# A sparse-attention stage with scores from unnormalized keys, and its inputs in four transfers

### What is the reference?

```python
def dsa_mla(h, ...):                      # h = rmsnorm(x)
    proj = h @ w_in
    c_q, c_kv, k_idx, w_idx = split(proj)  # 256, 128, 64, 8 columns
    c_q, c_kv, k_idx = rmsnorm of each
    q_idx = (c_q @ w_qidx).reshape(S, 8, 64) * 64 ** -0.5
    score = einsum('qh,qhs->qs', w_idx * 8 ** -0.5, relu(einsum('qhd,sd->qhs', q_idx, k_idx)))
    idx = top_k(where(causal, score, -inf), 128)
    q_lat = einsum('shd,chd->shc', (c_q @ w_uq).reshape(S, 16, 64), w_uk) * 64 ** -0.5
    p = softmax(q_lat . c_kv[idx] + rel_bias[bucket])       # 16 heads
    return (einsum('qhc,chd->qhd', p . c_kv[idx], w_uv)) @ w_o

x = x + dsa_mla(rmsnorm(x)); x = x + sqrelu_mlp(rmsnorm(x))         # layer 0
x = x + conformer_conv(rmsnorm(x)); x = x + sqrelu_mlp(rmsnorm(x))  # layer 1
out = rmsnorm(x)                          # SEQ 512, D_MODEL 1024, D_FF 4096, all float32
```

### Which lines change?

The input features and weights become one tensor, sent in four transfers of two feature tiles. Index keys and queries are projected with features on the partitions, so that no transpose is needed, and the scores are taken from unnormalized keys in four banks; the key norms' reciprocal roots (by pow on GpSimd) are spread over the rows by a matmul and multiplied into the summed scores. The query norm drops out of the ranking and scales the logits on their way out of PSUM. The key latents are projected after the scores. Weighted values are made transposed, a pair of heads at once in two column tiles, and the inverse sums are transposed instead of the outputs. In the products of w_o and the MLPs of layer 0, own rows and halo rows take turns by four chunks (by two tiles in w_o) instead of within a chunk. Here is the core of it:

```diff
-X_PARTS = ((0, 1), (1, 2), (2, 4), (4, 6), (6, 7), (7, 8))
+X_PARTS = ((0, 2), (2, 4), (4, 6), (6, 8))
+SCORE_BANKS, LATENT_BANKS = (6, 7, 0, 1), (1, 0, 4, 3)
...
-                sp.dma_start(xkT[:, first:end, :], keys_t[:, first:end, :]).then_inc(x_in[i], 16)
-                sp.dma_start(win[:, first:end, :], w_in[:, first:end, :]).then_inc(x_in[i], 16)
+                sp.dma_start(xin[:, first:end, :], first_in[:, first:end, :]).then_inc(x_in[i], 16)
...
+            def inverse_root(dst, v, y, t, steps):
...
+                link(pool.tensor_tensor(y, v, exponent[:, 0:v.shape[1]], ALU.pow))
...
-            for k in range(KT + 1):
-
-                if k < KT:
-                    pe.wait_ge(win_rdy, k + 1)
-                    for b in range(KB):
-                        last = pe.matmul(ps[:, b, 0:KV_COLS], xkT[:, k, P * b:P * b + P], win[:, k, 0:KV_COLS], start=k == 0,
-                                         stop=k == KT - 1)
...
+            def latent_keys(b, k):
+                return pe.matmul(ps[:, 5, P * b:P * b + P], xkT[:, k, P * b:P * b + P], win[:, k, Q_COLS:W_IN], start=k == 0,
+                                 stop=k == KT - 1)
+
+            for k in range(KT):
+                pe.wait_ge(win_rdy, k + 1)
+                for n in range(2):
+                    last = pe.matmul(ps[:, 2 + n, 0:ROWS], win[:, k, KW_COLS + P * n:KW_COLS + P * n + P],
+                                     own_keys(k), start=k == 0, stop=k == KT - 1)
...
+                for half in range(2):
+                    last = pe.matmul(ps[0:KW_COLS, half, 0:256], win[:, k, 0:KW_COLS], xkT[:, k, 256 * half:256 * half + 256],
+                                     start=k == 0, stop=k == KT - 1)
...
+                pe.matmul(ps[0:ROWS, SCORE_BANKS[h % 4], :], qiT[half, h // 2, :], kidT[half, :], start=True, stop=True).then_inc(
+                    sc_mm, 1)
...
+                        r = pe.matmul(ps[0:ROWS, 6, P * part:P * part + P], ones[:, 0:ROWS], rdiag[:, part, :], start=True, stop=True)
...
+            dve.tensor_tensor(score, score, ps[0:ROWS, 6, :], ALU.mult).then_inc(scaled, 1)
...
+                act.activation(lg[:, h, :], ps[0:ROWS, 6 + h % 2, :], ACT.Copy, scale=r5[0:ROWS, 4:5]).then_inc(lg_rdy, 1)
...
                 for k in range(KB):
-                    last = pe.matmul(ps[0:ROWS, 2 + pair % 2, D_HEAD * e:D_HEAD * e + D_HEAD], pT[:, e, ROWS * k:ROWS * k + ROWS],
-                                     val[:, k, D_HEAD * h:D_HEAD * h + D_HEAD], start=k == 0, stop=k == KB - 1)
+                    for e in range(2):
+                        h = 2 * pair + e
+                        last = pe.matmul(ps[D_HEAD * e:D_HEAD * e + D_HEAD, 2 + pair % 2, 0:ROWS],
+                                         val[:, k, D_HEAD * h:D_HEAD * h + D_HEAD], pT[:, h % 4, ROWS * k:ROWS * k + ROWS],
+                                         start=k == 0, stop=k == KB - 1)
...
+            def product(first_chunk, own, halo, own_bank, halo_bank, first, last, halo_first=False, second_half=0):
...
                 def own_rows():
...
+                    for part in range(4):
...
                 def halo_rows():
...
+                    for part in range(4):
```

More of the change, by code:

```diff
@@ L66 @@
 V_HALO, V_ALL = V_PW1 + 2 * KT, V_PW1 + 2 * KT + 1
+SCORE_BANKS, LATENT_BANKS = (6, 7, 0, 1), (1, 0, 4, 3)
+VALUE_ORDER = tuple((kb, part) for part in range(2) for kb in range(KB))
 UNITS, BATCH, ACT_BATCHES, ACT_PLACES = 4, 4, 3, 6
@@ L75, with program @@
 HALF = KT // 2
-PAUSES = {"first inputs": 8, "projection norms": 9, "key latents": 4, "index queries": 2, "exponentials": 8,
+PAUSES = {"first inputs": 8, "exponentials": 8,
           "first probabilities": 3, "deviations": 5, "gated rows": 14, "second pointwise sums": 8,
           "attention's sums": 6, "first MLP's sums": 4}
-def program(nc, keys_t, own_x, causal, first_gain, vectors, w_in, rel_bias, buckets, w_qidx, w_uq, w_uk, w_uv,
+def program(nc, first_in, own_x, causal, first_gain, vectors, rel_bias, buckets, w_qidx, w_uq, w_uk, w_uv,
             b_pw2, norm_final, weights, out):
@@ L154, in program @@
         y = sc[0:OWN, 3584:4608]
[L156 to L157 removed]
+        ss5, ms5, v5, r5, y5, t5 = (small[:, 5 * i:5 * i + 5] for i in range(6))
+        ksum, v4, r4, y4, t4 = (small[:, 128 + 4 * i:132 + 4 * i] for i in range(5))
+        exponent, v10 = small[:, 32:37], small[:, 148:149]
         wsc = small[0:ROWS, 40:48]
         m8 = small[0:ROWS, 48:56]
[L160 removed]
+        rmax, nmax, sums = (small[0:ROWS, 56 + 16 * i:72 + 16 * i] for i in range(3))
+        rsum = tiles(sc[0:ROWS, 704:960], P)
         ms, rr = [small[0:ROWS, 120 + i:121 + i] for i in range(4)], [small[0:ROWS, 124 + i:125 + i] for i in range(4)]
@@ L225, in slot_free @@
             elif c >= EARLY:
[L227 removed]
+                sp.wait_ge(kT_mm, 1)
                 sp.wait_ge(bias_added, HEADS)
@@ L320, in _ @@
[L320 to L337, removed]
+            act.wait_ge(gain_in, 16)
@@ new lines, in _ @@
+            act.wait_ge(cq_mm, 1)
+            for n in range(2):
+                act.activation(cqT[:, n, :], ps[:, 2 + n, 0:ROWS], ACT.Copy, scale=gain[:, G_QN + n:G_QN + n + 1]).then_inc(
+                    cqT_rdy, 1)
+            act.wait_ge(kid_mm, 2)
+            for half in range(2):
+                act.activation(kidT[IDX_DIM * half:IDX_DIM * half + IDX_DIM, 256:512], ps[0:IDX_DIM, 1, 0:256], ACT.Copy).then_inc(
+                    kid_rdy, 1)
+            newest = ps[IDX_DIM:KW_COLS, 1, 255:256]
@@ new lines, in _ @@
+                if h == 4:
+                    act.wait_ge(r4_rdy, 1)
+                    for b in range(KB):
+                        act.activation(rdiag[:, b, :], ident[:, :], ACT.Copy, scale=r4[:, b:b + 1]).then_inc(rdiag_rdy, 1)
+            act.activation(tiles(cqsq, ROWS), ps[:, 2:4, 0:ROWS], ACT.Square, scale=D_CQ ** -0.5).then_inc(cqsq_rdy, 1)
+            act.wait_ge(ones_rdy, 2)
+            act.wait_ge(xo_in, 16)
+            act.activation(junk[0:ROWS, :], x[:, :], ACT.Square, scale=D ** -0.5, accum_out=ss5[0:ROWS, 4:5]).then_inc(stat_rdy, 1)
@@ new lines, in _, with queries @@
+            act.wait_ge(cqsum_mm, 1)
+            act.activation(ms5[0:ROWS, 4:5], ps[0:ROWS, 2, 216:217], ACT.Copy).then_inc(stat_rdy, 1)
+            act.wait_ge(ckv_mm, 1)
+            for b in range(KB):
+                act.activation(kvsq[:, b, :], ps[:, 5, P * b:P * b + P], ACT.Square, scale=D_CKV ** -0.5,
+                               accum_out=ms5[:, b:b + 1]).then_inc(stat_rdy, 1)
+            def queries(n):
+                act.wait_ge(qh_mm, n + 1)
+                act.activation(qhT[:, 4 * n:4 * n + 4, :].rearrange("p k n -> p (k n)"), ps[:, 4 - n, 0:4 * ROWS], ACT.Copy,
+                               scale=D_HEAD ** -0.5).then_inc(qh_rdy, 1)
@@ L344, in _ @@
             queries(0)
             queries(1)
[L347 to L353, removed]
             latents = qlT.rearrange("p (g m e) n -> p g e m n", m=4, e=2)
+            act.wait_ge(r5_rdy, 1)
+            for b in range(KB):
+                act.activation(ckv[:, b, :], ps[:, 5, P * b:P * b + P], ACT.Copy, scale=r5[:, b:b + 1]).then_inc(ckv_rdy, 1)
@@ L355, in _ @@
             for n in range(4):
                 act.wait_ge(ql_mm, n + 1)
-                act.activation(latents[:, n % 2, n // 2], tiles(ps[:, (1, 4, 5, 0)[n], 0:4 * ROWS], ROWS),
+                act.activation(latents[:, n % 2, n // 2], tiles(ps[:, LATENT_BANKS[n], 0:4 * ROWS], ROWS),
                                ACT.Copy).then_inc(ql_rdy, 1)
-            take_values(2, 3)
-            load_table(ACT.Exp)
+            act.wait_ge(kT_mm, 1)
+            act.wait_ge(vec_in, 16)
+            act.activation(ckvT, ps[:, 7, :], ACT.Copy, scale=col(V_KVN)).then_inc(kT_rdy, 1)
@@ L361, in _, with take_values @@
+            def take_values(first):
+                for i in range(first, first + KB):
+                    kb, part = VALUE_ORDER[i]
+                    act.wait_ge(val_mm, i + 1)
+                    act.activation(val[:, kb, 512 * part:512 * part + 512], ps[:, 2 + i % 2, :], ACT.Copy).then_inc(val_rdy, 1)
             for h in range(HEADS):
+                if h == HEADS // 2:
+                    take_values(0)
                 if h == HEADS - 4:
-                    take_values(*range(4, 2 * KB))
+                    take_values(KB)
@@ L372, in _ @@
                 h = t - 2
-                if 0 <= h < HEADS:
+                if h >= 0:
                     act.wait_ge(pt_mm, h + 1)
[L375 to L382, removed]
+                    if h >= 4:
+                        act.wait_ge(pv_mm, h // 2 - 1)
+                    act.activation(pT[:, h % 4, :], ps[:, h % 2, 0:KB * ROWS], ACT.Copy).then_inc(pt_rdy, 1)
             def norm_stat(n, rows):
@@ new lines, in _ @@
+            dve.wait_ge(kid_mm, 1)
+            for half in range(2):
```

(160 more changed lines are left out.)

298 lines of the change are left out of this document (141 added, 157 removed).

### Where does the old version spend its time?

How to read it: one execution, slowest core, us unless ns; L and a number is a source line. 1 busy time by engine, 2 the same in 40 slices (tenths; PEclk the granted TensorE clock), 3 DMA queues, 4 the chain that set the end, 5 groups by cost and what they waited for, 6 DMA issues and landing times.

```text
span 331.0 us, 5415 instructions; the slowest of 8 cores (325.9 to 331.0 us)
## 1 busy us (share of the span) xinstructions
PE 313.7 (95%) x2256; PEld 158.5 (48%) x2256; DVE 105.7 (32%) x269; ACT 113.2 (34%) x307; POOL 21.7 (7%) x31
## 2 busy tenths in 40 slices
PE   6899898999999999999999999999989999999990
PEld 6788285238664433343333335765556433333320
DVE  1225589993521500000000006386974200000005
ACT  2363427669761110220021002386858101101202
POOL 1460000741000000000000000000000000000000
PEclk9999769999999999999999999999999999999997
DMA  6996999935835699999999999999995799999801
GB/s 160 324 293 181 261 300 340 352 125 174 335 127 171 213 314 314 339 353 350 338 348 337 353 345 334 291 345 347 347 343 236 231 311 337 351 344 347 365 1 32
DMA packets 16202, 93.55 MB, mean 283 GB/s; under 512 B 1857, under 2 KB 4081, under 8 KB 5810
## 3 DMA queue, kind: packets, MB, share of 16 engines
q1 hardware_dynamic: 15938, 93.16, 84.6%
q10 hardware_dynamic: 240, 0.05, 0.1%
HBM read 92.92 MB, written 0.28 MB: 282 GB/s over the span
## 4 chain that ended last, share of the span: by engine, by line
PE 82%; ACT 7%; DVE 5%; DMA 3%; issue 2%; SPq 1%; DVEq 0%
PE ps L867 42%; PE ps L875 12%; PE ps L850 4%; ACT attn_b L448 4%; PE ps L859 3%; DMA ring<-w_in 3%; PE ps L798 2%; PE ps L767 2%; PE ps L817 2%; PE ps L758 2%; PE ps L832 2%; PE ps L1069 2%; PE ps L971 1%; PE ps L902 1%; PE ps L840 1%
## 5 line engine op out<-in xcount | busy, mean ns | idle before, releaser
L867 PE MATMUL ps<-ring,sc 128*64 128x512 f32 (+1 forms) x448 | 90.1, 538 | 0.3 <-DVE sc L609 0.3
L867 PE MATMUL ps<-ring,attn_b 128*64 128x512 f32 x256 | 58.0, 598 | 0.0
L867 PEld LDWEIGHTS ps<-ring,sc 128*64 128x64 f32 x448 | 29.7, 136 | 46.6 <-issue 41.0
L395 ACT ACTIVATE attn_b<-ps 128x512 f32<-128x512 f32 x8 | 4.8, 598 | 85.3 <-PE ps L867 85.3
L867 PEld LDWEIGHTS ps<-ring,attn_b 128*64 128x64 f32 x256 | 17.1, 136 | 32.9 <-issue 32.9
L621 DVE SCALAR_TENSOR_TENSOR x<-ps,small,x 32x256 f32<-32x256 f32 x4 | 1.9, 481 | 88.6 <-PE ps L875 88.6
L875 PE MATMUL ps<-ring,sc 128*32 128x256 f32 (+1 forms) x576 | 28.6, 335 | 0.2 <-issue 0.2
L448 ACT ACTIVATE attn_b<-sc,vec 128x64 f32<-128x64 f32 x96 | 24.4, 342 | 3.6 <-DVE sc L655 3.6
L875 PEld LDWEIGHTS ps<-ring,sc 128*32 128x32 f32 x576 | 15.7, 109 | 16.3 <-issue 11.7
L758 PE MATMUL ps<-ones 128*128 128x128 f32 x142 | 20.1, 297 | 1.8 <-POOL ident L268 1.7
L758 PEld LDWEIGHTS ps<-ones 128*128 128x128 f32 x142 | 18.5, 207 | 5.0 <-issue 2.9
(11 more groups left out here) (156 smaller groups left out, 321.6 us busy)
## 6 DMA issues: line engine op xcount, KB each, us to landing
ring<-weights SPq DMA_DIRECT2D x80, 1024.0 KB, 22.5
ring<-reversed_bias SPq DMA_DIRECT2D x1, 1344.0 KB, 8.6
ring<-keys_t SPq DMA_DIRECT2D x4, 256.0 KB, 7.6
ring<-keys_t SPq DMA_DIRECT2D x2, 512.0 KB, 8.9
ring<-w_uq SPq DMA_DIRECT2D x1, 1024.0 KB, 14.1
ring<-w_in SPq DMA_DIRECT2D x4, 228.0 KB, 8.9
ring<-w_in SPq DMA_DIRECT2D x2, 456.0 KB, 9.6
ring<-w_qidx SPq DMA_DIRECT2D x1, 512.0 KB, 12.1
```

What stands on the lines that cost most here:

```text
L867: mm = pe.matmul(ps[OWN * half:OWN * half + OWN, bank, 0:n], side, w[:, n * half:n * half + n], start=first, stop=last)
```

### What were the times without the change?

| | before |
|---|---|
| measured time, median of 3 | 330.64 us |
| the profiled execution's own time | 332.8 us |
| span of its slowest core | 331.0 us |
| TensorE busy | 313.7 us (95%) |
| VectorE, ScalarE, GpSimd busy | 105.7, 113.2, 21.7 us |
| chain that ended last, by engine | PE 82%, ACT 7%, DVE 5%, DMA 3% |
| DMA | 93.55 MB, mean 283 GB/s |
| attention stage | to about 110 us of the span |

### Did it help?

Change in run time: +6.0%.

The changed kernel took 350.69 us (median of 4, 349.91 to 355.54) against 330.72 us for the kernel before: 1.0599 times as long, 95% interval 1.056 to 1.0639. The forecast was 322. Which executions the ratio keeps matters here: it drops those in which only one die is held back, and the two that it keeps of the changed kernel (350.87 and 349.91 us) have a pair of cores held back on each die.

The account below looks back on a forecast made before the run. The prediction took TensorE's matmuls to set the end, with ScalarE's copies and the weights' DMA as rival limits. It summed 330.6 - 2.7 - 3.5 - 2.3 = 322.1 and predicted 322 us, range 316.5 to 328.5.

Parts of the forecast that it names:

- Time taken from TensorE's order of work passes through to the end: From last inputs to final sums the chain stays almost wholly on TensorE's matmuls, so time taken from its order shortens the kernel.
- a falling clock as the way to a slower time: Larger input parts starve TensorE, half speed from projections to logits, late slots hold the weights: about 338 us; chance slower 0.03.
- Inputs 3.5 us earlier: Input loading: about 4 MB in 7.7 KB rows should land by about 16 us, where the last pair was used at 19.46.
- 2.7 us saved up to the last logit: Early stage through the logits: the last logit ends near 71.5 us instead of 74.2.
- Tail, 3.5 us saved: Attention tail: per head pair, two value groups of 0.65 us become one of 0.9; with a shorter drain, 3.5 us.
- First MLP, 2.3 us saved: First MLP: half as many changes of matmul shape between feature tiles save about 2.3 us.
- The sum, 322 us: Whole kernel: 330.6 less savings of 2.7, 3.5 and 2.3 gives 322.1 us.

### Why was the prediction wrong?

**The main cause of the measured 350.7 us is the clock of whole pairs of cores.** In the profiled execution cores 0, 1, 6 and 7 ran at 0.81 of full speed from about 89 us, in the attention tail, to about 248 us, in the convolution, and ended at 348.4 to 348.9 us; cores 2, 3 and 5 kept theirs and ended at 321.2 to 322.9. The same MLP pass takes 8.63 us on a slowed core and 7.09 on one that is not, the inverse of 0.81. 26 us lie between the cores, and the metric is the slowest. The changed kernel, timed again on another chip, took 330.10 and 330.98 us in two executions without such a pair, 350.09 with one pair and 381.96 with four cores held back; there the kernel before took 331.35 to 335.14 in six executions and 354.4 in a seventh with a pair held back. So the loss isn't in the amount of work.

**What the change does to the clock is half settled.** In the first measurement and on that second chip together the changed kernel had an execution of 349 us or more in 6 of 8, the kernel before in 2 of 11 (354.4 and 379.73 us; the clocks of the latter were not seen). With the early stage alone or the regrouped MLP alone it was 0 of 4 each, on the chip where the changed kernel had 2 of 4 and the kernel before 1 of 7; so few executions don't tell them apart. Which part makes it frequent, or whether it takes their sum, stays open: the tail alone was only timed on a chip that lowers every kernel's clock. The traces point no single way. In the changed kernel the onset at 88 to 89 us lies in the new tail. But with the new tail alone no core fell to 0.81 between 85 and 110 us, and it came in the first MLP, at 112 to 117 us. With the old tail and the regrouped MLP cores 0 to 3 were at 0.81 in the MLP's first passes, and with the new tail and the MLP's old order they kept 1.00 there on the same chip, yet were at 0.81 on another.

Point by point:

- *Time taken from TensorE's order of work passes through to the end.* This is the step that failed. It holds at a given clock; the sum had no term for the slowest core being granted less of it, and that term was 26 us (348.9 - 322.9). That the change makes such a loss more frequent is likely by the counts above and not shown. The forecast did name a falling clock as the way to a slower time, but as half speed after a starved TensorE, between projections and logits. What came was 0.81, after no idle time, and later. The Trainium skill's page "TensorE: Matmul & The Clock Gate", section "Seeing it yourself", has a peak-current limiter that takes a die to 13/16 of the clock while its cores run dense matmuls; 13/16 is 0.8125, and the trace's 0.81 agrees. The page has the whole die go down together, with a third busy core. Here cores 0 and 1 went down while 2 and 3 of the same die stayed at 1.00 with the same work, and the measurement decides.
- *Inputs 3.5 us earlier.* Mis-sized: the last pair is used at 18.39 us on core 2 where the forecast's core had it at 19.46, 1.1 us; core by core it is 0.6 to 2.8 us. The forecast let the queue move 345 GB/s; between 10 and 20 us core 2 got 326, against 298 before. The first tiles even come 2 us later (8.14 instead of 6.13), two of them in one transfer.
- *2.7 us saved up to the last logit.* Wrong in two ways. The 74.2 us of before was read on its slowest core, which had itself lost clock (0.63 from 40 to 50 us); on core 0 the last logits end at 71.4. After, on core 2, which never saw 0.81, they end at 73.75, so 2.3 us are lost, not 2.7 saved. And the column sums, eight one-column matmuls in 2.4 us (four of them new), are followed by half clock on seven of eight cores; scores that took 1.89 us take 3.42. Core 3, which kept its clock there, ends its last logits at 71.98 us, so at most 1.8 us are the clock's, and without them nothing would be saved either. The change also leaves out 15 filler matmuls in this stage, and no run tells their absence from the sums as the reason. With only the early stage changed the kernel took 337.53 us against 333.67, 1.3% more.
- *Tail, 3.5 us saved.* Right: from the last logit to the attention's last partial sum core 0 needed 33.1 us before (71.4 to 104.5), and core 2 needs 29.2 after (73.75 to 102.99). A pair's values take 0.81 us instead of twice 0.65, which over eight pairs is 3.9. With the new tail alone the kernel took 345.35 us where before took 348.49.
- *First MLP, 2.3 us saved.* Right in the rows: sixteen feature tiles take 21.15 us instead of 21.76, 2.4 us over 64. The kernel with that alone took 328.32 us against 333.67, 1.4% less by the ratio (0.9861); the two medians are 5.3 us apart, and the rows don't explain the rest.
- *The sum, 322 us.* That three cores ended at 321.2 to 322.9 is in part luck. The forecast took 8.5 us off 330.6, a figure set by a core that had lost clock early; from core 0 before (327.5 us) to core 2 after (322.9), neither of them ever at 0.81, it is 4.6 less, with the start losing where it should have saved. Even where no pair was held back, the slowest of eight was at 330.5, since each execution has cores at half clock two or three times before 60 us (mean 0.955 and about 328 us, against 0.986 and 322 to 323). That is the forecast's way to slower in a milder form.

### What carries over to other kernels?

Price a change on the slowest of all cores and executions, not on one good core: list the granted clock of every core before you read a duration off the page, since the page's own core may be the one that lost it. When a kernel is already 95% busy on TensorE, the clock of a pair of cores can cost more than the work saved: 4.6 us on a core that never saw 0.81 stand here against 26 us in each execution where a pair is held back. Parts are better taken singly: here the regrouped MLP alone gave 1.4%, and with the new tail 1.9% on a chip that holds every kernel back (341.98 to 348.49 us), while the early stage cost 4 to 6 us.

### What did the runs show of the hardware?

- Two cores of a pair (0 and 1, 2 and 3, and so on) share the lowered clock of 0.81. In the profiled execution of the changed kernel the stretch lasted about 159 us on all four cores concerned, and ended only in the convolution, where VectorE and ScalarE are the busy ones; on other chips the stretches were shorter and many, and again equal in both cores of a pair.
- In the first measurement it hit pairs in step. The first group of transposed values started, each counted from its own core's first instruction, at 78.86 and 79.10 us on cores 0 and 1 and at 78.62 and 78.57 on 6 and 7, which were slowed, and at 78.77 and 77.02 on 2 and 3 and 84.64 and 77.34 on 4 and 5, which were not. It is no rule: later two cores of a pair ended at 322.9 and 323.1 us and kept their clock, and on a chip that slows every kernel a pair went down whose cores ended almost 6 us apart (334.5 and 328.8). That being in step is a cause was not tried.
- A busy TensorE can lose its clock without idle time: with the early stage alone changed, core 0 counted 4.00 of 4.00 us busy from 26 to 30 us, with one-column matmuls in it, and was granted 0.57 from 30 to 34; core 3 was at 0.50 from 34 to 38.
- The chip can matter more than the change: the kernel before took 330.7, 333.7, 348.7 and 348.5 us in the four measurements, the last three on three different chips.
